# A quarter of the weighted sum of expert rows: from TensorE's diagonal matmul to GpSimd

## The chip, the core and the metric

The kernel runs on one core of one Trainium2 chip. The metric is device time in microseconds (us) of one execution. In the profile, PE is TensorE (matmuls) and PEld its weight loads, DVE is VectorE, ACT is ScalarE, POOL is GpSimd and SP is SyncE, whose queue issues plain DMAs. SBUF is the on-chip memory, PSUM the accumulators of TensorE.

## What is computed

One decoder layer on 1024 tokens of width 1024, all in float32. A mixer sublayer (projections, sliding-window attention, retention, gates, output projection, LayerNorm) gives `x1`. Then a retrieval sublayer picks for every token 8 heads x 16 experts out of 16384, each expert being one row `down` and one row `up` of 1024 numbers:

```
def block(args):                                     # 128 tokens
    xb, eb, gb = args
    down = jnp.take(expert_down, eb, axis=0)
    up = jnp.take(expert_up, eb, axis=0)
    act = jax.nn.gelu(jnp.einsum("phkd,pd->phk", down, xb), approximate=False)
    return jnp.einsum("phk,phkd->pd", gb * act, up)
...
x = layer_norm(DEEPNORM_ALPHA * x + y, ln_ffn_gain[l], ln_ffn_bias[l])
```

Each token thus needs 128 gathered pairs of rows (8 KB each), 128 dot products and a sum of 128 scaled `up` rows.

## The kernel before

Tokens go through in 4 blocks of 256, that is 2 tiles of 128 tokens, one token to a partition. A **slot** is one expert of each of the 128 tokens of a tile; a tile has 128 slots, a block 256. Slots are worked on in **groups** of two (`PAIR`), so a block has 128 groups (`GROUPS`), 64 to a tile (`TGROUPS`). For a group `g`:

- GpSimd issues two indirect DMAs (`gathers`, L332). Each brings 128 rows of 8 KB (down and up side by side), 1 MB, into one buffer of `rows`. There are 10 buffers (`RING`), so five groups can be under way. Ahead of them GpSimd waits on `up_done` until the buffers' last user (as a rule group g-5) is finished.
- VectorE (`dots`, L1016) waits for each gather to land and takes the dot product with `x1`.
- ScalarE (`weigh`) applies Gelu (L429), multiplies by the gate (L432, signalled as `gated`) and writes the two results as diagonals of 128x128 matrices into `diag` (L439). `diag` holds two groups, so L439 waits until TensorE is done with the group two back.
- TensorE (`up`, L656) multiplies the diagonal by the `up` half of the buffer. Per group these are 2 slots x 2 halves of 512 columns; the trace has two matmul records for each, so 8 per group. They add up in `acc`, in PSUM, over a tile's 128 slots, and the last signals `up_done`.

VectorE's `finish` then forms ALPHA*x1 + acc, the LayerNorm and the output. `publish` copies the new `x1n` to `x1` and lets a tile's dots begin.

Each engine runs its own instruction stream in the order written, and streams meet only by semaphores. While block b's groups run, the mixer of block b+1 is interleaved with them by `spread`, which ties the mixer's parts to the group number; in the last block there is no mixer. At the start of each block VectorE still ranks the experts of the second tile (`TAIL`), one piece after every second group, the odd ones, from group 5. The mixer's weights come over SP's queue in pairs of 1 MB: the first three pairs stay in SBUF (`KEPT` = 3), the other 32 are streamed through two buffers (`WRING`) once per block. Before the first block's groups begin, the mixer of that block runs alone.

## Time and profile before

| | |
|---|---|
| device time, median of 3 runs | 3460.09 us (3458.14 to 3460.24) |
| profiled execution, first to last instruction | span 3459.1 us |
| profiled execution, its own time | not timed apart from the span, which is 1.0 us under the median |
| PE busy | 3023.4 us (87%), 10624 matmul records |
| DVE busy | 2045.5 us (59%) |
| ACT busy | 882.6 us (26%) |
| POOL busy (issue of gathers) | 1110.7 us (32%) |
| gathered rows | 1073.81 MB of 1229.42 MB moved |

Busy shares are means over the whole span. The kernel's stages have different limits, so the stretches of the timeline have to be read one by one. "DMA share" is the mean busy share of the 16 DMA engines, and "PEclk" the granted clock of TensorE as a share of 2.4 GHz.

### The profile page before, as it was taken

Reading aid. Unit: us, or ns where it says so; the run is one execution under the profiler, and the core shown is the slowest. Engines: PE = TensorE matmul, PEld = TensorE weight load, DVE = VectorE, ACT = ScalarE, POOL = GpSimd, SP = SyncE. Lnnn points to the kernel's source line nnn. Section 1 sums busy time; section 2 is a strip of 40 time slices with the busy share of each in tenths; the row PEclk is TensorE's granted clock in tenths of the full one; section 3 lists DMA queues with packets and bytes.
Section 4 is the critical chain, followed back from the end, with each engine's and each line's share of the span. In section 5 each row is a group of like instructions: output and inputs, shape, how many; then the busy total and the mean of one; then the engine's idle time right before and its main releaser. Section 6 shows DMA issues by size and latency. Waiting matters only on the chain.

```text
span 3459.1 us, 36088 instructions
## 1 busy us (share of the span) xinstructions
PE 3023.4 (87%) x10624; PEld 1799.6 (52%) x10624; DVE 2045.5 (59%) x4817; ACT 882.6 (26%) x2952; POOL 1110.7 (32%) x1028
## 2 busy tenths in 40 slices
PE   8987689999999678999999868999999977877776
PEld 7875245666755234666665424566665523322222
DVE  2227785454377686645457778546546878655454
ACT  2001224322122222522222222432212222322222
POOL 0000433333233343323223433333233334434432
PEclk9999899999999889999999989999999988999999
DMA  4333999999989998989999998999999999999997
GB/s 160 133 122 111 416 355 389 357 355 406 374 348 372 405 359 342 397 337 392 401 351 381 396 368 350 402 355 362 405 368 363 368 386 381 408 427 427 427 427 329
DMA packets 169265, 1229.42 MB, mean 355 GB/s; under 512 B 18784, under 2 KB 18912, under 8 KB 20064
## 3 DMA queue, kind: packets, MB, share of 16 engines
q0 software_dynamic: 147456, 1073.81, 77.5%
q1 hardware_dynamic: 20448, 148.99, 10.8%
q10 hardware_dynamic: 1152, 4.19, 0.3%
q8 instruction: 88, 1.44, 0.2%
q14 instruction: 121, 0.99, 0.1%
HBM read 1222.72 MB, written 4.19 MB: 355 GB/s over the span
## 4 chain that ended last, share of the span: by engine, by line
PE 58%; DVE 19%; DMA 13%; issue 8%; ACT 2%; DVEq 1%; POOL 0%; POOLq 0%; SPq 0%; ACTq 0%
PE ps L656 28%; PE ps L515 16%; DMA rows<-rows_dram,expert 13%; DVE rows L1016 6%; PE ps L510 4%; PE ps L620 3%; PE ps L607 3%; DVE vr L700 1%; DVE pick8k L907 1%; DVE pick8k L912 1%; DVE ret L914 1%; PE ps L528 1%; PE ps L549 1%; DVE maskedT L703 1%; PE ps L641 1%
## 5 line engine op out<-in xcount | busy, mean ns | idle before, releaser
L656 PE MATMUL ps<-rows,diag 128*128 128x512 f32 x4096 | 1908.5, 617 | 355.2 <-ACT diag L439 355.0
L332 POOL DMA_INDIRECT rows<-rows_dram,expert x1024 | 1110.5, 1084 | 2315.0 <-PE ps L656 1769.0
L1016 DVE CUSTOM_DVE_ANT_0 rows<-rows,x 128x1024 f32<-128x1024 f32 x1024 | 1226.0, 1224 | 764.7 <-DMA rows<-rows_dram,expert 727.4
L656 PEld LDWEIGHTS ps<-rows,diag 128*128 128x128 f32 x4096 | 785.7, 197 | 1375.1 <-issue 873.5
L515 PE MATMUL ps<-xT,weights 128*128 128x256 f32 x2560 | 569.8, 381 | 4.5 <-DVE ret L819 3.6
L515 PEld LDWEIGHTS ps<-xT,weights 128*128 128x128 f32 x2560 | 488.2, 191 | 98.6 <-issue 35.1
L439 ACT ACTIVATE diag<-const,hact 128x128 f32<-128x128 f32 x1024 | 355.2, 394 | 643.9 <-PE ps L656 633.1
L429 ACT ACTIVATE hact<-hdot 128x2 f32<-128x2 f32 x512 | 102.5, 200 | 1200.9 <-DVE hdot L1016 1200.2
L432 ACT ACTIVATE hact<-hact,gate 128x1 f32<-128x1 f32 x1024 | 245.6, 286 | 16.7
L620 PEld LDWEIGHTS ps<-weights,merged 128*128 128x128 f32 x1024 | 116.3, 192 | 7.6 <-issue 7.6
L510 PEld LDWEIGHTS ps<-weights,xT 128*128 128x128 f32 x1024 | 116.5, 192 | 6.6 <-issue 6.6
L620 PE MATMUL ps<-weights,merged 128*128 128x128 f32 x1024 | 116.5, 275 | 1.4 <-DVE merged L843 1.4
L510 PE MATMUL ps<-weights,xT 128*128 128x128 f32 x1024 | 116.9, 275 | 0.0
L393 ACT ACTIVATE pick8k<-ps 128x512 f32<-128x512 f32 x40 | 23.9, 597 | 282.3 <-PE ps L515 221.7
L840 DVE SCALAR_TENSOR_TENSOR pick8k<-pick8k,ps 128x512 f32<-128x512 f32 x32 | 22.0, 687 | 115.5 <-PE ps L607 115.2
L1016 DVE DVE_READ_ACCUMULATOR2_ANT hdot<- 128x1 f32 x1024 | 84.2, 82 | 0.0
L515 PE MATMUL ps<-xT,kept_weights 128*128 128x256 f32 x320 | 72.9, 386 | 8.2 <-DMA kept_weights<-weights_dram 8.2
L515 PEld LDWEIGHTS ps<-xT,kept_weights 128*128 128x128 f32 x320 | 62.0, 194 | 20.8 <-DMA kept_weights<-weights_dram 8.2
L852 DVE SCALAR_TENSOR_TENSOR x1n<-x1n,ps 128x512 f32<-128x512 f32 x16 | 11.0, 688 | 100.6 <-PE ps L620 100.6
L696 DVE MAX8 maskedT<-ps 128x8 f32<-128x128 f32 x64 | 18.5, 290 | 74.5 <-ACT merged L416 73.7
L607 PE MATMUL ps<-attnT,weights 128*128 128x256 f32 x256 | 60.5, 379 | 0.9 <-ACT pick8k L403 0.9
L607 PE MATMUL ps<-pick8k,weights 128*128 128x256 f32 x256 | 60.5, 379 | 0.0
(135 smaller groups left out, 1448.3 us busy)
## 6 DMA issues: line engine op xcount, KB each, us to landing
weights<-weights_dram SPq DMA_DIRECT2D x128, 1024.0 KB, 7.9
rows<-rows_dram,expert POOLq DMA_INDIRECT x1024, 10.2
xT<-xT_dram SPq DMA_DIRECT2D x4, 1024.0 KB, 4.8
x1n<-xn_dram SPq DMA_DIRECT2D x4, 1024.0 KB, 13.4
out_dram<-x ACTq DMA_DIRECT2D x8, 512.0 KB, 8.9
kept_weights<-weights_dram SPq DMA_DIRECT2D x3, 1024.0 KB, 10.2
par<-par_dram SPq DMA_DIRECT2D x1, 2308.0 KB, 20.9
const<-const_dram SPq DMA_DIRECT2D x1, 714.0 KB, 8.2
```

The costliest lines, as they stand in the source:

```text
L332: pool.indirect_dma_start(out=rows[:, buf].rearrange("p a d -> p (a d)"), out_offset=None, in_=rows_d, in_offset=bass.IndirectOffsetOnAxis ...
L429: act.activation(hact[:, g % DEPTH, :], hdot[:, g % DEPTH, :], ACT.Gelu).then_inc(gelu_done, 1)
L432: ins = act.activation(hact[:, g % DEPTH, i:i + 1], hact[:, g % DEPTH, i:i + 1], ACT.Copy, scale=gate[:, t, s0 + i:s0 + i + 1])
L439: ins = act.activation(diag[:, g % 2, i, :], ident, ACT.Copy, scale=hact[:, g % DEPTH, i:i + 1])
L510: last = pe.matmul(o, xT[:, k, t * P:t * P + P], w[:, u, k, :], start=k == 0, stop=k == KD - 1)
L515: last = pe.matmul(bank[:, u * NT:u * NT + NT], w[:, u, k, :], xT[:, k, :], start=k == 0, stop=k == KD - 1)
L528: last = pe.matmul(bank[:, j * NT:(j + 1) * NT], qT[half, 2 * i + j, c * P:c * P + P], kT[half, c:c + 2, :].rearrange("p a n -> p (a n)"), ...
L549: last = pe.matmul(bank[half], v[:, c + k, half], probsT[:, k, :], start=k == 0, stop=k == 1)
L607: last = pe.matmul(bank[:, side * NT:side * NT + NT], w[:, m % 2, side * 4 + k, :], src[:, k, :], start=k == 0, stop=k == 3)
L620: last = pe.matmul(o, merged[:, k, t * P:t * P + P], w[:, u, k, :], start=k == 0, stop=k == KD - 1)
L656: last = pe.matmul(acc[:, t, n * 512:n * 512 + 512], diag[:, g % 2, i, :], rows[:, buf, 1, n * 512:n * 512 + 512], start=s0 + i == 0, stop ...
L1016: ins = dve.tensor_tensor_reduce(rows[:, buf, 0, :], rows[:, buf, 0, :], x1[:, t, :], 1.0, 0.0, ALU.mult, ALU.add, hdot[:, g % DEPTH, i:i ...
```

## The change

Every group with g % 4 == 1 (`ON_POOL`) no longer goes to TensorE. ScalarE writes no diagonal for it. GpSimd instead, in a new function `add`, scales both `up` halves in place by the two weights (two tensor_scalar on 128x1024), then adds each to `total` (two tensor_tensor on 128x1024), a new tile in SBUF with 1024 numbers for every token of the block. `total` starts as ALPHA*x1n, written by one more VectorE instruction behind `publish`, and `finish` adds `acc` to it. GpSimd does the work for group g-4 (`POOL_LAG`) ahead of the gathers of group g. A buffer that such a group used is free when its second addition is done (`total_step`). To make room in SBUF, `KEPT` goes from 3 to 2, so 33 weight pairs are streamed per block.

```
+ON_POOL = [g for g in range(GROUPS) if g % 4 == 1]
+ON_TENSOR = [g for g in range(GROUPS) if g % 4 != 1]
+POOL_LAG = 4
...
-KEPT = 3
+KEPT = 2
...
             n = max([m for m in range(g) if PLACE[m] == PLACE[g]], default=None)
             if n is None:
-                return at(b, GROUPS, max(m for m in range(GROUPS) if PLACE[m] == PLACE[g]) + 1 - GROUPS) if started(b) else None
-            return at(b, GROUPS, n + 1)
+                if not started(b):
+                    return None
+                b, n = b - 1, max(m for m in range(GROUPS) if PLACE[m] == PLACE[g])
+            return (total_step[n // TGROUPS], on_pool(b, n)) if n in ON_POOL else (up_done, on_tensor(b, n))
...
+            def add(b, g):
+
+                if g not in ON_POOL:
+                    return
+                t, first = g // TGROUPS, on_pool(b, g) - PAIR
+                if g % TGROUPS == 1:
+                    pool.wait_ge(published, at(b, TILES, t + 1))
+                pool.wait_ge(gated, at(b, GROUPS, g + 1))
+                settle(pool)
+                for i in range(PAIR):
+                    up = rows[:, buffer(g, i), 1, :]
+                    pool.tensor_scalar(up, up, hact[:, g % DEPTH, i:i + 1], None, ALU.mult).then_inc(up_scaled, 1)
+                for i in range(PAIR):
+                    pool.wait_ge(up_scaled, at(b, len(ON_POOL) * PAIR, ON_POOL.index(g) * PAIR + PAIR))
+                    pool.wait_ge(total_step[t], first + i)
+                    pool.tensor_tensor(total[:, t, :], total[:, t, :], rows[:, buffer(g, i), 1, :],
+                                       ALU.add).then_inc(total_step[t], 1)
...
+                    if g >= POOL_LAG:
+                        add(b, g - POOL_LAG)
+                    elif started(b):
+                        add(b - 1, g - POOL_LAG + GROUPS)
                     if used_before(b, g) is not None:
-                        pool.wait_ge(up_done, used_before(b, g))
+                        let_go, value = used_before(b, g)
+                        pool.wait_ge(let_go, value)
                         settle(pool)
...
+            for g in range(GROUPS - POOL_LAG, GROUPS):
+                add(BLOCKS - 1, g)
...
                 act.wait_ge(dots_done, at(b, GROUPS, g + 1))
+                if g - DEPTH in ON_POOL:
+                    act.wait_ge(total_step[(g - DEPTH) // TGROUPS], on_pool(b, g - DEPTH))
+                elif g - DEPTH + GROUPS in ON_POOL and started(b):
+                    act.wait_ge(total_step[TILES - 1], on_pool(b - 1, g - DEPTH + GROUPS))
                 act.activation(hact[:, g % DEPTH, :], hdot[:, g % DEPTH, :], ACT.Gelu).then_inc(gelu_done, 1)
...
+                if g in ON_POOL:
+                    return
+                n = ON_TENSOR.index(g)
                 act.wait_ge(gated, at(b, GROUPS, g + 1))
-                if g > 1 or started(b):
-                    act.wait_ge(up_done, at(b, GROUPS, g - 1))
+                if n > 1 or started(b):
+                    act.wait_ge(up_done, at(b, len(ON_TENSOR), n - 1))
                 for i in range(PAIR):
-                    ins = act.activation(diag[:, g % 2, i, :], ident, ACT.Copy, scale=hact[:, g % DEPTH, i:i + 1])
+                    ins = act.activation(diag[:, n % 2, i, :], ident, ACT.Copy, scale=hact[:, g % DEPTH, i:i + 1])
                 ins.then_inc(diag_ready, 1)
...
             def up(b, g):
 
+                if g in ON_POOL:
+                    return
...
-                pe.wait_ge(diag_ready, at(b, GROUPS, g + 1))
+                pe.wait_ge(diag_ready, on_tensor(b, g))
                 for i in range(PAIR):
                     buf = buffer(g, i)
                     for n in range(2):
-                        last = pe.matmul(acc[:, t, n * 512:n * 512 + 512], diag[:, g % 2, i, :],
+                        last = pe.matmul(acc[:, t, n * 512:n * 512 + 512], diag[:, ON_TENSOR.index(g) % 2, i, :],
                                          rows[:, buf, 1, n * 512:n * 512 + 512],
                                          start=s0 + i == 0, stop=s0 + i == SLOTS - 1, skip_group_check=True)
...
                 dve.tensor_copy(x1[:, t, :], x1n[:, t, :]).then_inc(published, 1)
+                dve.tensor_scalar(total[:, t, :], x1n[:, t, :], ALPHA, None, ALU.mult).then_inc(total_step[t], 1)
...
-                dve.wait_ge(up_done, at(b, GROUPS, TGROUPS * (t + 1)))
-                dve.scalar_tensor_tensor(out=out, in0=out, scalar=ALPHA, in1=acc[:, t, :],
-                                         op0=ALU.mult, op1=ALU.add).then_inc(acc_read, 1)
+                dve.wait_ge(up_done, on_tensor(b, TGROUPS * (t + 1) - 1))
+                dve.wait_ge(total_step[t], on_pool(b, TGROUPS * (t + 1) - 1))
+                dve.tensor_tensor(out, total[:, t, :], acc[:, t, :], ALU.add).then_inc(acc_read, 1)
```

How the streams move. GpSimd's stream, before, in the code of the first block: four groups, with the semaphores waited for (an indirect DMA is one "DMA rows" row, and two of them are one group):

```order
L332 DMA rows<-rows_dram,expert 128x2048 [waits up_done]
L332 DMA rows<-rows_dram,expert 128x2048
L332 DMA rows<-rows_dram,expert 128x2048 [waits up_done]
L332 DMA rows<-rows_dram,expert 128x2048
L332 DMA rows<-rows_dram,expert 128x2048 [waits up_done]
L332 DMA rows<-rows_dram,expert 128x2048
L332 DMA rows<-rows_dram,expert 128x2048 [waits up_done]
L332 DMA rows<-rows_dram,expert 128x2048
```

And four groups of the same stream now:

```order
L351 TENSOR_SCALAR rows<-rows,hact 128x1024 [waits gated]
L351 TENSOR_SCALAR rows<-rows,hact 128x1024
L355 TENSOR_TENSOR total<-total,rows 128x1024 [waits total_step0,up_scaled] x2
L373 DMA rows<-rows_dram,expert 128x2048 [waits up_done]
L373 DMA rows<-rows_dram,expert 128x2048
L373 DMA rows<-rows_dram,expert 128x2048 [waits total_step0]
L373 DMA rows<-rows_dram,expert 128x2048
L373 DMA rows<-rows_dram,expert 128x2048 [waits up_done]
L373 DMA rows<-rows_dram,expert 128x2048
L373 DMA rows<-rows_dram,expert 128x2048 [waits up_done]
L373 DMA rows<-rows_dram,expert 128x2048
```

Four compute instructions now stand in GpSimd's stream ahead of every fourth pair of gathers, behind a wait on `gated`. The pair that follows reuses the buffers of a TensorE group (`up_done`), the next one those just added up (`total_step0`).

TensorE's stream inside the loop, before, around the attention of the next block (L656 is one group of the weighted sum, four matmuls as written; the other rows belong to the mixer):

```order
L656 MATMUL ps<-rows,diag 128x512 x4
L525 REGISTER_ALU
L528 MATMUL ps<-kT,merged 128x256 x2
L525 REGISTER_ALU
L528 MATMUL ps<-kT,merged 128x256 x2
L652 REGISTER_ALU
L656 MATMUL ps<-rows,diag 128x512 x4
L652 REGISTER_ALU
L656 MATMUL ps<-rows,diag 128x512 x4
L515 MATMUL ps<-xT,weights 128x256 x16
L652 REGISTER_ALU
L656 MATMUL ps<-rows,diag 128x512 x4
```

And the same place now, where L708 is the group's line:

```order
L708 MATMUL ps<-rows,diag 128x512 x4
L575 REGISTER_ALU
L578 MATMUL ps<-kT,merged 128x256 x2
L575 REGISTER_ALU
L578 MATMUL ps<-kT,merged 128x256 x2
L704 REGISTER_ALU
L708 MATMUL ps<-rows,diag 128x512 x4
L538 REGISTER_ALU
L565 MATMUL ps<-xT,weights 128x256 x16
L704 REGISTER_ALU
L708 MATMUL ps<-rows,diag 128x512 x4
```

From the first L528 shown to the projection's 16 matmuls (L515, now L565) there were two groups and is now one; the mixer's own rows are the same.

## Rows read from the trace of the kernel before

**Rows 1.** Stretches: length; PE, PEld, DVE, ACT, POOL busy (instructions); PEclk, DMA share, GB/s

```profile
343.00:500.00 157.00, 108.38 (x229) 46.49 (x230) 122.94 (x339) 37.38 (x132) 65.16 (x60) 0.86 0.96 391
500.00:950.00 450.00, 445.91 (x1812) 290.78 (x1811) 229.31 (x462) 128.94 (x420) 146.10 (x134) 1.00 0.94 372
950.00:1120.00 170.00, 159.56 (x547) 99.10 (x546) 124.76 (x335) 43.79 (x150) 57.39 (x52) 0.96 0.92 359
1120.00:1330.00 210.00, 154.94 (x335) 67.36 (x334) 163.29 (x422) 51.75 (x180) 82.60 (x71) 0.86 0.93 376
1330.00:1750.00 420.00, 416.45 (x1646) 269.68 (x1645) 214.16 (x435) 123.71 (x400) 136.74 (x128) 1.00 0.95 376
1750.00:1900.00 150.00, 139.56 (x547) 90.44 (x546) 101.21 (x256) 35.88 (x123) 46.68 (x44) 0.98 0.94 368
1900.00:2150.00 250.00, 193.14 (x483) 92.46 (x482) 197.75 (x519) 63.71 (x223) 99.70 (x87) 0.91 0.93 375
2150.00:2570.00 420.00, 416.60 (x1667) 270.94 (x1667) 210.99 (x429) 122.47 (x395) 134.61 (x128) 1.00 0.94 376
2570.00:2750.00 180.00, 169.54 (x629) 108.15 (x628) 130.66 (x338) 44.80 (x154) 58.30 (x54) 0.98 0.95 372
2750.00:2960.00 210.00, 156.48 (x317) 64.62 (x316) 167.94 (x439) 54.57 (x191) 86.77 (x76) 0.88 0.94 377
2960.00:3420.00 460.00, 348.20 (x753) 136.09 (x753) 239.32 (x400) 132.25 (x473) 193.54 (x189) 1.00 1.01 426
```

**Rows 2.** Chain of work in the mixer of block 1: start, length, what

```profile
...
1504.27 6.87 PE ps L656 x16
...
1511.14 7.14 PE ps L510 x64
...
```

**Rows 3.** One 50 us stretch of block 1, columns as in group 1

```profile
1650.00:1700.00 50.00, 50.00 (x175) 32.94 (x174) 20.54 (x34) 11.07 (x39) 16.86 (x16) 1.00 1.00 410
```

**Rows 4.** Costliest groups, the GpSimd one: busy, mean ns, idle before

```profile
L332 POOL DMA_INDIRECT rows<-rows_dram,expert x1024 | 1110.5, 1084 | 2315.0 <-PE ps L656 1769.0 <-DVE expert L917 343.1 <-issue 202.8
```

**Rows 5.** Last block, one group in order of time: start, length, engine, line, [idle before]

```profile
3003.48 0.94 POOL L332 DMA_INDIRECT rows<-rows_dram,expert  x1 [2.66 <-PE ps L656]
...
3004.72 0.99 POOL L332 DMA_INDIRECT rows<-rows_dram,expert  x1 [0.30 <-issue]
...
3006.02 1.23 DVE L1016 CUSTOM_DVE_ANT_0 rows<-rows,x 128x1024 f32<-128x1024 f32 x1 [1.11 <-DMA rows<-rows_dram,expert]
...
3008.03 0.69 ACT L439 ACTIVATE diag<-const,hact 128x128 f32<-128x128 f32 x2
...
3008.39 0.94 POOL L332 DMA_INDIRECT rows<-rows_dram,expert  x1 [2.68 <-PE ps L656]
...
3008.78 3.70 PE L656 MATMUL ps<-rows,diag 128*128 128x512 f32 x8 [1.20 <-ACT diag L439]
```

**Rows 6.** First block, a gather issued behind running dots

```profile
401.74 1.22 DVE L1016 CUSTOM_DVE_ANT_0 rows<-rows,x 128x1024 f32<-128x1024 f32 x1
401.78 1.99 POOL L332 DMA_INDIRECT rows<-rows_dram,expert  x1 [0.30 <-issue]
...
402.88 0.08 DVE L1016 DVE_READ_ACCUMULATOR2_ANT hdot<- 128x1 f32 x1
```

**Rows 7.** The first gather of all, with empty DMA queues

```profile
343.60 1.07 POOL L332 DMA_INDIRECT rows<-rows_dram,expert  x1 [343.14 <-DVE expert L917]
...
349.25 1.22 DVE L1016 CUSTOM_DVE_ANT_0 rows<-rows,x 128x1024 f32<-128x1024 f32 x1 [3.54 <-DMA rows<-rows_dram,expert]
```

**Rows 8.** VectorE at 128x1024: a copy, and a two-input tensor_tensor (ns min/median/max)

```profile
L969 DVE COPY x<-x1n x8: 687/692/718, 345.0 to 2972.7; 128x1024 f32<-128x1024 f32 x8
...
L912 DVE TENSOR_TENSOR pick8k<-pick8k,ret x32: 1224/1224/1226, 282.9 to 2952.8; 128x1024 f32<-128x1024 f32 x32
```

**Rows 9.** TensorE in the first mixer: start, length, what

```profile
17.23 13.98 PE L515 MATMUL ps<-xT,kept_weights 128*128 128x256 f32 x64
...
43.89 7.17 PE L515 MATMUL ps<-xT,weights 128*128 128x256 f32 x32
```

More of the change, by code:

```diff
@@ L42 @@
 DEPTH = 4
+TOTAL_STEPS = 1 + PAIR * (TGROUPS // 4)
 _ROUNDS = -(-GROUPS // (RING // PAIR))
@@ L196, in build @@
         x1 = sb("x1", [P, TILES, D])
+        total = sb("total", [P, TILES, D])
         hdot = sb("hdot", [P, DEPTH, PAIR])
@@ L221, in build @@
         up_done, acc_read = sem("up_done"), sem("acc_read")
+        up_scaled = sem("up_scaled")
+        total_step = [sem(f"total_step{t}") for t in range(TILES)]
         out_ready, stored = sem("out_ready"), sem("stored")
@@ L260, in arrived, with on_tensor, on_pool @@
             return at(b, 16 * PLACE.count(PLACE[g]), 16 * PLACE[:g + 1].count(PLACE[g]))
+        def on_tensor(b, g):
+            return at(b, len(ON_TENSOR), sum(n <= g for n in ON_TENSOR))
+        def on_pool(b, g):
+            t = g // TGROUPS
+            return at(b, TOTAL_STEPS, 1 + PAIR * sum(n // TGROUPS == t and n <= g for n in ON_POOL))
         def used_before(b, g):
@@ L936, in mixer @@
                         if started(b):
-                            dve.wait_ge(diag_ready, at(b - 1, GROUPS, TGROUPS * (t + 1)))
+                            dve.wait_ge(gated, at(b - 1, GROUPS, TGROUPS * (t + 1)))
                         dve.tensor_tensor(gate[:, t, :].rearrange("p (h k) -> p h k", h=PH), topv[:, :, :],
```

## The prediction

> **What bounds the kernel now.** I read the 3459.1 us span by stretches first, cut where TensorE's load changes [rows 1]. The first 343 us hold no groups of expert rows and are not shown. Four kinds follow; GpSimd's instruction counts give the groups (two gathers each), and I reckon in rounds of four groups, since the change repeats every four.
>
> *Full* (500 to 950, 1330 to 1750, 2150 to 2570: 1290 us): TensorE is busy 1279 of 1290 us at full clock. 390 gathers are 48.75 rounds, 26.5 us each. The chain of work runs through TensorE alone, groups and mixer pieces in turn; 16 matmul records, two groups, take 6.87 us, so a group costs 3.44 us [rows 2]. But DMA is nearly full too: share 0.94 or 0.95, 372 to 376 GB/s [rows 1], and where the share reached 1.00 beside a full TensorE it moved 410 GB/s [rows 3].
>
> *Query* (950 to 1120, 1750 to 1900, 2570 to 2750: 500 us): 150 gathers, 18.75 rounds of 26.7 us; TensorE busy 94%, VectorE 71%.
>
> *Early* (343 to 500, 1120 to 1330, 1900 to 2150, 2750 to 2960: 827 us): 294 gathers, 36.75 rounds of 22.5 us. VectorE, ranking, is busy 79%, TensorE 74%, DMA 0.93 to 0.96: no one is full.
>
> *Last* (2960 to 3420, no mixer: 460 us): 189 gathers, 23.6 rounds of 19.5 us. DMA share 1.01 at 426 GB/s, TensorE 76%: DMA alone is the limit. A group's gather is issued 4.9 us behind the last one's [rows 5].
>
> So TensorE's relief can pay in 1790 us only, and what it makes GpSimd do is paid everywhere, since GpSimd's stream also issues every gather.
>
> **The change part by part.** *TensorE and ScalarE lose* a group per round: 3.44 us of TensorE and two diagonals, 0.69 us of ScalarE [rows 5], which is no limit anywhere. In the full stretches a round could fall to 26.5 - 3.44 = 23.0 us by TensorE. By DMA the same bytes at 410 instead of 375 GB/s take 26.5 x 375 / 410 = 24.2. I take 24.5, a little short of the DMA floor, since transfers still come in bursts: -2.0 x 48.75 = -96 us. In the query stretches VectorE's and ScalarE's chains stand between the matmuls, so I take half of TensorE's part, -1.6 x 18.75 = -30 us (bounds 0 and -64).
>
> *GpSimd gains* four instructions per round. The trace has no such instruction on GpSimd. VectorE at the same 128x1024 takes 0.69 us for a copy and 1.22 for a two-input operation [rows 8]. Low end: GpSimd as fast, 2 x 0.69 + 2 x 1.22 = 3.8 us. High end: twice the two-input row, 2.45 us each, and each held up by a whole dot of 1.22 us: 14.7 us. That dots hold GpSimd up is seen on gathers: one issued at 401.78, 0.04 us behind the start of a dot, took 1.99 us and ended 0.9 us after that dot's result was read at 402.88, where a free one takes 0.94 [rows 6, 5]; the mean of all 1024 is 1.08 [rows 4]. I take one 1.22 row per input read, 1.22 for a scaling and 2.45 for an addition, 7.4 us, as the operations differ from VectorE's rows only in engine, and 2.5 us of waiting (two of four behind a dot, between none and four). Together an `add` of 9.9 us. The Trainium skill (GPSIMD Engine Reference, "Performance versus the Vector engine") gives 4497 ns for a two-input addition of 2048 float32 numbers on GpSimd. An estimate from it is 2.25 us for 1024, which, at 60 us for each microsecond of `add` (below), would make the sum 24 us lower; no row here shows such an addition.
>
> In the *last* stretch GpSimd then works 8 gathers x (1.02 + 0.30 to the next) = 10.6 us [rows 1, 5] plus 9.9 = 20.5 us a round against 19.5. The dependent loop agrees. Gathers of group p+4 stand behind `add` of p in the stream. The first gather of a pair has its data used 5.65 us after issue with empty queues [rows 7], the second 2.45 later at the pace of this stretch; then a dot 1.23, 0.78 to the diagonal or, now, the addition [rows 5], then 9.9: 20.0 us. So +1.0 x 23.6 = +24 us.
>
> In the *early* stretches GpSimd needs 8 x (1.14 + 0.30) + 9.9 = 21.4 us of 22.5, so it fits, but its 7.4 us of work holds dots up. Dots fill 9.8 of 22.5 us, so 7.4 x 0.43 = 3.2 us of it falls on them; VectorE idles 4.8 us a round and takes most of that. I take +0.9 x 36.75 = +33 us (bounds 0 and 3.2 a round).
>
> *The new wait*: `add` waits for `gated` of p at the head of GpSimd's stream. Queued behind it are the gathers of p+4 to p+7, and VectorE's dots wait for those. In the full stretches ScalarE reaches `gated` of p once TensorE has done p-3, two groups ahead of TensorE's own turn, which covers the `add`; without that cover each round pays up to 9.9 us less the DMA backlog. ScalarE's Gelu of p+4 also waits for `add` of p, but the gathers of p+4 come later than that anyway.
>
> *One pair of weights more is streamed* in each later block: 1.05 MB at 410 GB/s, 2.6 us; three blocks, mostly beside a full DMA, +6 (bounds 0 and 8). In the first block the third pair's matmuls begin before 31.2 us and end there, which frees the buffer for a load needed at 43.89 [rows 9]; 12.7 us cover it, and the 2.6 us of its bytes are what would show without them. *The start of `total`* adds a copy-like 0.69 us [rows 8] on VectorE per tile, 8 in all, between `publish` and the dots: +3 (0 to 5.6). `finish` swaps one instruction for another of its shape. The very last `add`, of group 125, lies beside two later groups' dots and matmuls; uncovered it would be 9.9 us once.
>
> Sum against the profiled execution: -96 - 30 + 24 + 33 + 6 + 3 = -60, 3459.1 - 60 = 3399; the median of the runs lies 1.0 above that execution's span, so **3400 us**. All low ends (`add` 3.8, no loss, full stretches at 24.2, query -64: -176) give 3284. All high ends (`add` 14.7: last +137, early +136, full -34, query -15, rest +9) give 3693.
>
> **The rivals.** (a) *GpSimd and dots alternate strictly.* Every instruction of `add` meets the dot that its forerunner held up: three dots, 7.4 + 3.7 = 11.1 us. For it speaks the gather that waited out a dot [rows 6], against it that the mean gather lost only 0.15 us [rows 4]. Last 21.7 a round, +52; early +1.6, +59; the gains stay: -6, 3454 us. The Trainium skill (SBUF — State Buffer, "Who interferes with whom") says that a VectorE instruction with two SBUF inputs and a GpSimd instruction that reads SBUF exclude each other, and that the second fully blocks. By that rule the alternation would hold for whole instructions, and the waiting gather agrees, with its 1.99 us.
>
> (b) *GpSimd's queue becomes the bound*, slower: every instruction waits for a dot, `add` 12.3. Last 22.9 a round, +80; early +2.2, +81; half the gains, -63; +9: +107, 3567 us. Each microsecond of `add` costs 23.6 + 36.75 = 60 us, so from an `add` of about 10.9 us on the change loses.
>
> (c) *DMA was the bound in the full stretches*, so nothing is gained there and only the costs stay: +24 + 33 + 9, 3526 us. Share 0.94 and 426 GB/s without the mixer speak for some of it, TensorE's unbroken busy time against it.
>
> (d) *`add` hides*: its instructions run back to back, 7.4 us. Last 18.0 of 19.5, no loss; early +15: 3358 us.
>
> **How the numbers follow.** Forecast 0.38, (a) 0.20, (b) 0.17, (c) 0.08, (d) 0.17. Within 0.2% (7 us) counts as no change, about what a measurement of this kernel can tell. Faster: forecast, (d) and a third of (a), 0.62; same: 0.09, from (a); slower: (b), (c) and the rest of (a), 0.29. The forecast's own range is 3340 to 3450. The range 3310 to 3570 reaches from beyond (d) to (b).
>
> **What would show it.** Full stretches' rounds near 24.5 us with DMA share near 1.0; last stretch's rounds near 20.5 with GpSimd nearly without idle time and DMA below 426 GB/s; `add` spans of about 9.9 us from first scaling to last addition, and dots stretched or late by up to 2.45 us. I am wrong if an addition takes over 3 us, if the full stretches keep 26 us a round, or if gathers wait for `gated` where TensorE was full.

## Result and profile after

The changed kernel takes 3835.19 us (median of 4 runs, 3826.76 to 3841.18) against 3459.40 us (3458.14 to 3460.24) of the kernel before: a ratio of 1.108, 95% interval 1.106 to 1.111. The forecast of 3400 us and its range up to 3570 us are both missed, on the slow side.

The page of the profile after (busy share by engine; the chain by engine; the costliest groups: busy, mean ns of one, idle before):

```profile
span 3824.9 us, 34814 instructions
...
PE 2770.3 (72%) x9600; PEld 1685.2 (44%) x9600; DVE 2513.8 (66%) x4825; ACT 801.6 (21%) x2696; POOL 2717.6 (71%) x1540
...
POOL 22%; DVE 20%; issue 16%; PE 16%; DMA 15%; ACT 2%; DVEq 0%; POOLq 0%; ACTq 0%
...
L1069 DVE CUSTOM_DVE_ANT_0 rows<-rows,x 128x1024 f32<-128x1024 f32 x1024 | 1608.1, 1596 | 912.1 <-DMA rows<-rows_dram,expert 884.1
L373 POOL DMA_INDIRECT rows<-rows_dram,expert x1024 | 1216.4, 1188 | 930.0 <-DVE expert L969 342.1
...
L351 POOL TENSOR_SCALAR rows<-rows,hact 128x1024 f32<-128x1024 f32 x256 | 792.5, 3104 | 135.7 <-ACT hact L479 129.4
L355 POOL TENSOR_TENSOR total<-total,rows 128x1024 f32<-128x1024 f32 x256 | 708.5, 2768 | 26.6 <-POOL rows L351 1.0
```

TensorE did lose its work (2770 us busy against 3023 us), but GpSimd went from 1111 to 2718 us and now has the largest share of the chain. Its idle time behind TensorE in front of gathers was 1769 us [rows 4]; in the changed kernel it is 306 us. The four operations of `add` are 1501 us of GpSimd. VectorE's dots, which nobody edited, went from 1224 ns and 1226 us in all to 1596 ns and 1608 us.

Where in a block it happens: groups 0 to 32, 32 to 96 and 96 to 127 of block 1 and 36 to 124 of block 3, cut by their gathers. The first row answers to the early stretches [rows 1], the second to the full, the third to the query, the fourth to the last (columns as in group 1):

```profile
1208.00:1434.00 226.00, 130.04 (x268) 58.77 (x269) 183.32 (x389) 43.47 (x155) 178.43 (x97) 0.75 0.79 317
1434.00:1867.00 433.00, 382.43 (x1543) 253.96 (x1542) 261.35 (x423) 108.80 (x354) 334.28 (x193) 0.94 0.90 363
1867.00:2101.00 234.00, 172.84 (x593) 108.38 (x591) 176.52 (x393) 49.81 (x167) 166.88 (x96) 0.89 0.84 334
3228.00:3770.00 542.00, 295.75 (x528) 115.94 (x528) 308.00 (x371) 105.85 (x396) 476.00 (x264) 0.77 0.85 342
```

No stretch is faster than before. The last one is the plainest: DMA fell from 426 to 342 GB/s while GpSimd was busy 476 of 542 us. What GpSimd waited for in that stretch (us in total, times, longest):

```profile
POOL rows L373 <- issue: 45.8, 150, 0.3
POOL rows L351 <- ACT hact L479: 9.3, 19, 1.5
POOL rows L373 <- POOL total L355: 4.1, 22, 0.8
POOL rows L373 <- PE ps L708: 2.0, 4, 1.1
```

476 us of work and 50 us of gaps behind its own instructions are 526 of 542 us; only 11 us are waits for another engine. So GpSimd is the bound there. TensorE's granted clock, 0.77 in that stretch as a mean over its two levels (1.2 and 2.4 GHz), is not: GpSimd waited for TensorE 2.0 us in all. One round of it in order of time (start, length, what, idle before):

```profile
3304.78 6.66 POOL L351 TENSOR_SCALAR rows<-rows,hact 128x1024 f32<-128x1024 f32 x2 [0.15 <-ACT hact L479]
3305.18 1.80 DVE L1069 CUSTOM_DVE_ANT_0 rows<-rows,x 128x1024 f32<-128x1024 f32 x1 [1.35 <-DMA rows<-rows_dram,expert]
...
3307.51 1.23 DVE L1069 CUSTOM_DVE_ANT_0 rows<-rows,x 128x1024 f32<-128x1024 f32 x1 [0.53 <-DMA rows<-rows_dram,expert]
...
3311.53 5.63 POOL L355 TENSOR_TENSOR total<-total,rows 128x1024 f32<-128x1024 f32 x2
...
3312.42 2.53 DVE L1069 CUSTOM_DVE_ANT_0 rows<-rows,x 128x1024 f32<-128x1024 f32 x1 [1.10 <-DMA rows<-rows_dram,expert]
...
3315.00 3.25 DVE L1069 CUSTOM_DVE_ANT_0 rows<-rows,x 128x1024 f32<-128x1024 f32 x1
...
3317.31 1.82 POOL L373 DMA_INDIRECT rows<-rows_dram,expert  x1 [0.16 <-POOL total L355]
...
3323.97 1.23 DVE L1069 CUSTOM_DVE_ANT_0 rows<-rows,x 128x1024 f32<-128x1024 f32 x1 [4.58 <-DMA rows<-rows_dram,expert]
...
3329.02 6.71 POOL L351 TENSOR_SCALAR rows<-rows,hact 128x1024 f32<-128x1024 f32 x2 [0.15 <-ACT hact L479]
```

An `add` runs from 3304.78 to 3317.16: 12.4 us, not 9.9 (the mean is 12.3 in this stretch and 11.9 over the execution). The next begins 24.24 us later. No gather is issued during it, so VectorE later sits idle 4.58 us for data. Two dots beside the additions take 2.53 and 3.25 us. Of the two shown beside the scalings one takes 1.80 and one the usual 1.23; the second began 0.10 us before a scaling, and it was that scaling which took longer, 3.83 us (the two shown as one line of 6.66 us are 2.84 and 3.83). All scalings, additions and dots of the execution (ns min/median/max):

```profile
L351 POOL TENSOR_SCALAR rows<-rows,hact x256: 2832/2854/4889, 359.7 to 3800.6; 128x1024 f32<-128x1024 f32 x128
...
L355 POOL TENSOR_TENSOR total<-total,rows x256: 2337/2716/3385, 366.4 to 3807.0; 128x1024 f32<-128x1024 f32 x128
...
L1069 DVE CUSTOM_DVE_ANT_0 rows<-rows,x x1024: 1210/1225/3418, 348.6 to 3805.4; 128x1024 f32<-128x1024 f32 x171
```

At their shortest, two scalings and two additions take 10.3 us of GpSimd, at their mean 11.7. The difference, 1.4 us, is what holding up costs GpSimd; the other 0.2 us of the mean `add` lie between instructions.

Who held up whom can be read from starts and ends in this trace. All 187 dots that began while an addition ran ended 1.08 to 1.15 us after that addition's end, however early in it they began; all 143 additions that began under a dot with more than 0.08 us to run ended 2.19 to 2.26 us after that dot's end. So a dot and an addition take turns as whole instructions. A scaling holds a dot up only in its first microsecond: of the 169 dots that began later in one, 154 took no more than 1.25 us. A scaling that begins under a dot mostly waits for it too: 47 of 64 such ended about 2.7 us after the dot. Of the 381 us by which the dots are longer than 1.224 us each, 324 belong to dots that began inside an addition.

For all kernels below, the microseconds of a round of four groups, from the starts of the gathers (last less first, divided by the rounds between; columns 2 to 4 are means over blocks 1 and 2, the last two are block 3):

| kernel | groups 0-32 (ranking) | 32-96 (full) | 96-127 (query) | block 3, 0-32 (ranking) | block 3, 36-124 (last) |
|---|---|---|---|---|---|
| before | 23.6 | 26.3 | 26.0 | 21.4 | 19.8 |
| after | 28.1 | 27.0 | 29.9 | 26.6 | 24.7 |
| e1_kept2 | 23.5 | 26.4 | 26.5 | 21.3 | 19.7 |
| e2_narrow | 23.6 | 23.9 | 25.7 | 21.8 | 19.8 |
| e6_eighth | 25.7 | 25.6 | 29.4 | 23.9 | 22.3 |
| e5_behind | 27.0 | 26.5 | 29.5 | 25.8 | 23.6 |
| e7_eighth_behind | 25.1 | 26.4 | 28.0 | 23.1 | 21.0 |
| e9_writes | 24.9 | 25.7 | 27.8 | 23.2 | 22.7 |
| e3_act_scales | 24.9 | 25.1 | 26.5 | 23.2 | 20.1 |
| e8_act_behind | 26.2 | 24.9 | 27.8 | 24.2 | 20.1 |
| e10_act_writes | 23.6 | 24.4 | 25.7 | 22.1 | 19.7 |
| e11_act_middle | 23.5 | 24.9 | 26.5 | 21.1 | 20.1 |

Every kernel has some 32 rounds of ranking, 48 full, 23 of query and 24 last. The excess of the changed kernel over the one before is then 32 x 4.7 + 48 x 0.7 + 23 x 3.9 + 24 x 4.9 = 391 us. That is a little much, as block 0, not in the table, loses less. Summed over all blocks, the gathers of the two traces stand 144 us (ranking), 24 (full), 89 (query) and 124 (last) further apart; with 14 us less elsewhere this is the 366 us between the two profiled spans.

TensorE's granted clock fell too: in the full stretch 0.94 against 1.00, in the query stretch 0.89 against 0.96 to 0.98 [rows 1]. One place of the full stretch (start, length, what, idle before):

```profile
1485.47 3.75 PE L578 MATMUL ps<-kT,merged 64*128 64x256 f32 x8 [5.06 <-issue]
1490.61 6.14 PE L708 MATMUL ps<-rows,diag 128*128 128x512 f32 x8 [1.39 <-ACT diag L489]
```

Behind 5.06 us without a matmul the granted clock is 0.50 (1.2 GHz) from 1486 to 1495 us, and the eight matmuls of a group take 6.14 us; sixteen take 6.87 at full clock [rows 2]. This group stands on the chain of the stretch that ended last, so slower matmuls behind longer waits are some part of the loss; how much, no run here separates.

### The profile page after: what moved, and what is told of

Read it like the earlier page. It is cut to its first block, busy times and chain, and to the rows that moved or that the text cites. A ratio compares the mean times of both kernels' runs of the same rounds, so it can differ in the third digit from the quotient of the medians.

```text
span 3824.9 us, 34814 instructions
## 1 busy us (share of the span) xinstructions
PE 2770.3 (72%) x9600; PEld 1685.2 (44%) x9600; DVE 2513.8 (66%) x4825; ACT 801.6 (21%) x2696; POOL 2717.6 (71%) x1540
## 4 chain that ended last, share of the span: by engine, by line
POOL 22%; DVE 20%; issue 16%; PE 16%; DMA 15%; ACT 2%; DVEq 0%; POOLq 0%; ACTq 0%
DMA rows<-rows_dram,expert 15%; DVE rows L1069 9%; PE ps L708 8%; POOL total L355 8%; POOL rows L373 7%; POOL rows L351 6%; PE ps L565 3%; PE ps L670 2%; DVE vr L752 1%; PE ps L560 1%; DVE pick8k L964 1%; PE ps L657 1%; DVE pick8k L959 1%; DVE ret L966 1%; DVE pick8k L763 1%
## 5 line engine op out<-in xcount | busy, mean ns | idle before, releaser
L708 PE MATMUL ps<-rows,diag 128*128 128x512 f32 x3072 | 1614.3, 679 | 840.1 <-ACT diag L489 839.8
L1069 DVE CUSTOM_DVE_ANT_0 rows<-rows,x 128x1024 f32<-128x1024 f32 x1024 | 1608.1, 1596 | 912.1 <-DMA rows<-rows_dram,expert 884.1
L373 POOL DMA_INDIRECT rows<-rows_dram,expert x1024 | 1216.4, 1188 | 930.0 <-DVE expert L969 342.1
L708 PEld LDWEIGHTS ps<-rows,diag 128*128 128x128 f32 x3072 | 649.1, 219 | 1717.2 <-ACT diag L489 986.9
L351 POOL TENSOR_SCALAR rows<-rows,hact 128x1024 f32<-128x1024 f32 x256 | 792.5, 3104 | 135.7 <-ACT hact L479 129.4
L355 POOL TENSOR_TENSOR total<-total,rows 128x1024 f32<-128x1024 f32 x256 | 708.5, 2768 | 26.6 <-POOL rows L351 1.0
L565 PE MATMUL ps<-xT,weights 128*128 128x256 f32 x2688 | 602.4, 383 | 13.4 <-DVE ret L871 12.5
L565 PEld LDWEIGHTS ps<-xT,weights 128*128 128x128 f32 x2688 | 515.9, 192 | 114.1 <-issue 35.6
L489 ACT ACTIVATE diag<-const,hact 128x128 f32<-128x128 f32 x768 | 266.5, 394 | 89.3 <-PE ps L708 56.7
L670 PE MATMUL ps<-weights,merged 128*128 128x128 f32 x1024 | 119.9, 280 | 10.9 <-DVE merged L895 10.9
L670 PEld LDWEIGHTS ps<-weights,merged 128*128 128x128 f32 x1024 | 119.1, 196 | 18.0 <-DVE merged L895 11.9
L691 PE MATMUL ps<-keys,attnT 128*128 128x128 f32 x256 | 45.2, 331 | 73.4 <-ACT attnT L389 72.7
L691 PEld LDWEIGHTS ps<-keys,attnT 128*128 128x128 f32 x256 | 39.1, 232 | 88.0 <-ACT attnT L389 66.8
L892 DVE SCALAR_TENSOR_TENSOR pick8k<-pick8k,ps 128x512 f32<-128x512 f32 x32 | 21.8, 682 | 77.6 <-PE ps L657 77.6
L657 PEld LDWEIGHTS ps<-attnT,weights 128*128 128x128 f32 x256 | 51.6, 203 | 34.0 <-ACT pick8k L446 17.7
```

The source lines that it names most:

```text
L351: pool.tensor_scalar(up, up, hact[:, g % DEPTH, i:i + 1], None, ALU.mult).then_inc(up_scaled, 1)
L355: pool.tensor_tensor(total[:, t, :], total[:, t, :], rows[:, buffer(g, i), 1, :], ALU.add).then_inc(total_step[t], 1)
L373: pool.indirect_dma_start(out=rows[:, buf].rearrange("p a d -> p (a d)"), out_offset=None, in_=rows_d, in_offset=bass.IndirectOffsetOnAxis ...
L489: ins = act.activation(diag[:, n % 2, i, :], ident, ACT.Copy, scale=hact[:, g % DEPTH, i:i + 1])
L565: last = pe.matmul(bank[:, u * NT:u * NT + NT], w[:, u, k, :], xT[:, k, :], start=k == 0, stop=k == KD - 1)
L657: last = pe.matmul(bank[:, side * NT:side * NT + NT], w[:, m % 2, side * 4 + k, :], src[:, k, :], start=k == 0, stop=k == 3)
```

## The experiments

**e1_kept2**: the kernel before, with one weight pair more streamed.

```diff
-KEPT = 3
+KEPT = 2
```

> The kernel before with only KEPT = 2, so that one more pair of weights is streamed per block. All three theories (work: GpSimd's instructions for a round of four groups take longer than the round; order: gathers stand behind the add and its wait on gated; port: GpSimd's reads hold VectorE's dots up) expect no more than the 0 to 8 us of the prediction's term, 3459 to 3467 us. Over 3480 would mean that the smaller store of weights is part of the loss.

Measured: 3464.68 us against 3462.17, ratio 0.9998 [0.9984, 1.0012]. The extra pair costs nothing that can be measured (the interval is -6 to +4 us); this part of the change is cleared.

**e2_narrow**: the changed kernel with every wait, signal and place in the streams, and GpSimd's four operations on 8 of 1024 columns; the rest of those groups' rows is left out of the sum.

```diff
-up = rows[:, buffer(g, i), 1, :]
+up = rows[:, buffer(g, i), 1, 0:8]
...
-pool.tensor_tensor(total[:, t, :], total[:, t, :], rows[:, buffer(g, i), 1, :],
+pool.tensor_tensor(total[:, t, 0:8], total[:, t, 0:8], rows[:, buffer(g, i), 1, 0:8],
```

> The changed kernel with its four GpSimd instructions on 8 columns instead of 1024; every wait and the order of the stream stay, and the rest of those groups' rows is left out of the sum. Work: an add shrinks from some 12.5 us to about 1 us, nothing is lost and TensorE's relief stays, 3320 to 3380 us. Port: the same, since nothing long is read. Order: the wait for gated at the head of the stream stays, so most of the loss stays, over 3600 us.

Measured: 3336.03 us (3334.48 to 3342.12), ratio 0.963 [0.961, 0.965]. Its GpSimd operations (ns min/median/max):

```profile
L351 POOL TENSOR_SCALAR rows<-rows,hact x256: 295/306/2352, 358.8 to 3306.4; 128x8 f32<-128x8 f32 x128
L355 POOL TENSOR_TENSOR total<-total,rows x256: 199/200/1287, 360.5 to 3308.0; 128x8 f32<-128x8 f32 x128
```

And two of its stretches, the full one of block 1 and the last (columns as in group 1):

```profile
1294.00:1677.00 383.00, 368.37 (x1545) 247.92 (x1544) 208.89 (x423) 108.77 (x355) 168.38 (x193) 0.98 0.99 411
2847.00:3283.00 436.00, 287.46 (x529) 115.31 (x528) 226.64 (x372) 105.84 (x396) 242.07 (x265) 0.82 1.01 426
```

So the order and the waits, `gated` among them, cost nothing by themselves, and TensorE's relief is worth 3462 - 3336 = 126 us. The full stretches reach DMA share 0.99 and 411 GB/s. Everything the change loses therefore comes with the length of the GpSimd work: the time it takes in its stream, and what it holds up or slows meanwhile.

**e6_eighth**: the changed kernel with every eighth group on GpSimd, half the work.

```diff
-ON_POOL = [g for g in range(GROUPS) if g % 4 == 1]
-ON_TENSOR = [g for g in range(GROUPS) if g % 4 != 1]
+ON_POOL = [g for g in range(GROUPS) if g % 8 == 1]
+ON_TENSOR = [g for g in range(GROUPS) if g % 8 != 1]
```

> The changed kernel with every eighth group on GpSimd. Work: 16 gathers of 1.35 us and one add of 12.5 us are 34 us in eight groups that take 39 us in the last stretch and over 44 elsewhere, so GpSimd is no limit; half of TensorE's relief, 3400 to 3460 us. Order: half as many stops of the same length, half of the loss, about 3640 us. Port: half as much reading, half of the loss, about 3640 us.

Measured: 3628.72 us, ratio 1.047 [1.044, 1.049]. A full queue of GpSimd alone can't be the cause, since here it isn't full. Its last stretch:

```profile
3079.00:3571.00 492.00, 333.25 (x616) 131.48 (x616) 269.84 (x373) 114.09 (x420) 334.51 (x221) 0.85 0.91 377
```

What GpSimd waited for in it (us in total, times, longest):

```profile
POOL rows L373 <- PE ps L708: 86.7, 30, 6.9
POOL rows L373 <- issue: 43.9, 136, 2.1
POOL rows L351 <- ACT hact L479: 25.2, 10, 4.0
POOL rows L373 <- POOL total L355: 1.7, 11, 0.2
```

GpSimd waits 112 of 492 us for other engines, and a round still takes 22.3 us against 19.8. An explanation that fits is the pause: an `add` stops the gathers for about 12 us, and with five groups of buffers that may not be made up before the next one. The next two runs try it.

**e5_behind** and **e7_eighth_behind**: e5 is the changed kernel, e7 is e6_eighth, each with an `add` placed one pair of gathers later, directly ahead of the pair that needs its buffers.

```diff
+ADD_AT = {p: add_ahead_of(p) for p in ON_POOL}
...
-                    if g >= POOL_LAG:
-                        add(b, g - POOL_LAG)
-                    elif started(b):
-                        add(b - 1, g - POOL_LAG + GROUPS)
+                    for p, n in ADD_AT.items():
+                        if n == g + GROUPS and started(b):
+                            add(b - 1, p)
+                        elif n == g:
+                            add(b, p)
```

> The changed kernel with each add moved one pair of gathers later in GpSimd's stream, right ahead of the pair that reuses its own buffers, so that one group more is on its way while the add runs. Stop (each add stands in front of gathers longer than the DMA backlog lasts, 4.8 us a round in the last stretch): one more group is 4.9 us of transfer, the loss is gone, about 3400 us. Full (at every fourth group GpSimd has no idle time left, 24.3 us a round): nothing to gain, 3750 to 3835 us. Port (GpSimd's reads slow the dots): unchanged, 3835 us.

> Every eighth group on GpSimd, with the add one pair later as in e5. GpSimd is busy about half of the time here. Stop: the 5 us a stop seen with every eighth group are covered by the one more group, so 3400 to 3440 us with half of TensorE's relief. Port: the reading is the same as with every eighth group, so unchanged, about 3630 us.

Measured: e5 3757.87 us, ratio 1.086 [1.084, 1.088]; e7 3583.99 us, 1.036 [1.032, 1.040]. One more pair ahead of the pause gives back 77 and 45 us. In e5 a part of that goes with shorter dots, 1546 ns in the mean against 1596; in e7 they hardly changed (1399 against 1409). In e7's last stretch a round falls from 22.3 to 21.0 us, so the pause does matter there, but neither kernel comes near the one before. So the pause alone isn't the cause either.

**e9_writes**: the changed kernel, GpSimd's four operations replaced by four writes of constants that read nothing and last about as long; the groups on GpSimd are left out of the sum (`settle` raises a semaphore of the kernel's own).

```diff
-pool.tensor_scalar(up, up, hact[:, g % DEPTH, i:i + 1], None, ALU.mult).then_inc(up_scaled, 1)
+pool.memset(rows[:, buffer(g, i), :, :], 0.0).then_inc(up_scaled, 1)
...
-pool.tensor_tensor(total[:, t, :], total[:, t, :], rows[:, buffer(g, i), 1, :],
-                   ALU.add).then_inc(total_step[t], 1)
+settle(pool)
+pool.memset(rows[:, buffer(g, 0):buffer(g, 0) + 2, :, :], 0.0).then_inc(total_step[t], 1)
```

> The changed kernel with GpSimd's four instructions replaced by writes of zeros of together 12288 numbers a partition, with the same waits and place in the stream; those groups' rows are left out of the sum. GpSimd reads nothing. If an add then takes about 10 to 12 us: stop and full expect 3700 to 3850 us; port expects dots of 1.22 us and most of the loss gone, under 3550 us.

Measured: 3577.90 us (3575.90 to 3586.86), ratio 1.034 [1.032, 1.037], between the ranges that were expected. The writes and the dots (ns min/median/max):

```profile
L350 POOL MEMSET rows<- x256: 1800/1806/1941, 359.5 to 3550.6; 128x2048 f32 x128
L355 POOL MEMSET rows<- x256: 3512/3512/3857, 363.2 to 3556.2; 128x4096 f32 x128
L1068 DVE CUSTOM_DVE_ANT_0 rows<-rows,x x1024: 1206/1225/1297, 348.5 to 3556.4; 128x1024 f32<-128x1024 f32 x171
```

A piece of the last stretch (columns as in group 1), and one `add` of it in order of time:

```profile
3050.00:3500.00 450.00, 262.59 (x480) 105.27 (x480) 206.05 (x335) 95.58 (x357) 378.21 (x237) 0.78 0.93 369
```

```profile
3207.43 3.55 POOL L350 MEMSET rows<- 128x2048 f32 x2
3211.15 7.17 POOL L355 MEMSET rows<- 128x4096 f32 x2 [0.18 <-POOL rows L350]
...
3229.76 3.55 POOL L350 MEMSET rows<- 128x2048 f32 x2 [1.30 <-ACT hact L478]
```

The four writes are 10.6 us, the shortest scalings and additions 10.3, so this is the work of `add` with nothing held up: no dot is longer than 1.30 us. The program still loses 3578 - 3336 = 242 us to e2_narrow, by the time that GpSimd's work takes in its stream, with nothing held up. In this last stretch GpSimd is busy 378 of 450 us and spends most of the rest in the gaps behind its own instructions, as in the changed kernel. The other 3835 - 3578 = 257 us come only with the operations that read: dots at 1596 instead of 1225 ns, and an `add` of 11.9 us in the mean instead of 10.9.

**e3_act_scales**: the changed kernel with the scalings moved to ScalarE; GpSimd only adds.

```diff
-                    up = rows[:, buffer(g, i), 1, :]
-                    pool.tensor_scalar(up, up, hact[:, g % DEPTH, i:i + 1], None, ALU.mult).then_inc(up_scaled, 1)
...
+                        up = rows[:, buffer(g, i), 1, :]
+                        act.activation(up, up, ACT.Copy, scale=hact[:, g % DEPTH, i:i + 1]).then_inc(up_scaled, 1)
```

> The changed kernel with the two scalings on ScalarE (two activations on 128x1024 in place), so that GpSimd only adds. Work: an add of 5.6 us, GpSimd needs 10.6 + 5.6 = 16.2 us of a last-stretch round of 19.5 and about 17 of the others, so the loss is gone and TensorE's relief stays: 3340 to 3400 us. Order: the add still stands ahead of the gathers and ends about as late as the scalings allow, over 3650 us. Port: the two additions held dots up most (2.5 and 3.2 us against 1.8 beside a scaling), so over half of the loss stays, about 3650 us.

Measured: 3443.32 us (3438.03 to 3455.01), ratio 0.994 [0.992, 0.996], again between the ranges expected: more is gained than order or port said, less than work said. Scalings on ScalarE, additions on GpSimd, and the dots (busy, mean ns, idle before):

```profile
L479 ACT ACTIVATE rows<-rows,hact 128x1024 f32<-128x1024 f32 x256 | 280.0, 1141 | 4.2
...
L352 POOL TENSOR_TENSOR total<-total,rows 128x1024 f32<-128x1024 f32 x256 | 695.7, 2718 | 172.4 <-ACT rows L479 150.3
...
L1065 DVE CUSTOM_DVE_ANT_0 rows<-rows,x 128x1024 f32<-128x1024 f32 x1024 | 1447.3, 1443 | 661.6 <-DMA rows<-rows_dram,expert 629.2
```

Taking the scalings off GpSimd wins 392 of the 499 us between the changed kernel and e2_narrow. With them goes ScalarE's wait on `total_step` ahead of Gelu, but ScalarE shows no wait for GpSimd in the changed kernel's trace. The last stretch is back at 20.1 us a round. The dots are still long (1443 ns), and the ranking stretches still 1.3 to 1.8 us a round above before.

**e8_act_behind**: e3_act_scales with the additions one pair of gathers later, by the edit of e5_behind.

```diff
+                    for p, n in ADD_AT.items():
+                        if n == g + GROUPS and started(b):
+                            add(b - 1, p)
+                        elif n == g:
+                            add(b, p)
```

> Scalings on ScalarE as in e3, and the add one pair later. Stop: what is left of the loss in e3 against e2, 107 us, goes, 3340 to 3380 us, faster than both kernels. Port: dots stand behind the two additions as before, unchanged at about 3440 us.

Measured: 3507.57 us, ratio 1.013 [1.011, 1.015]: 64 us worse than e3, where the stop theory expected a gain and the port theory no change. Its dots (busy, mean ns, idle before):

```profile
L1077 DVE CUSTOM_DVE_ANT_0 rows<-rows,x 128x1024 f32<-128x1024 f32 x1024 | 1590.5, 1587 | 582.4 <-DMA rows<-rows_dram,expert 551.2
```

The dots take 143 us more than in e3: 185 of them begin inside an addition, 159 in e3. So in the later place the additions meet more dots, and GpSimd waits longer for TensorE in front of its gathers (902 us in all against 718). If the shorter pause gave anything back, it was less than this costs; the two were not separated.

**e10_act_writes**: e3_act_scales with the two additions replaced by two writes of together 5.3 us; the groups on GpSimd are left out of the sum.

```diff
-pool.tensor_tensor(total[:, t, :], total[:, t, :], rows[:, buffer(g, i), 1, :],
-                   ALU.add).then_inc(total_step[t], 1)
+settle(pool)
+pool.memset(rows[:, buffer(g, 0):buffer(g, 0) + i + 1, :, :], 0.0).then_inc(total_step[t], 1)
```

> e3 (scalings on ScalarE) with GpSimd's two additions replaced by two writes of zeros, 2048 and 4096 numbers a partition, 5.3 us by the lengths seen in e9 (1.81 and 3.51 us) against two additions of 2.72; these groups' rows are left out of the sum. Length (an add of over 5 us in front of the gathers still costs): unchanged, about 3440 us. Port (VectorE's dots are held up while GpSimd reads): the 107 us that e3 lies above e2 mostly go, 3340 to 3370 us.

Measured: 3366.52 us (3362.03 to 3373.29), ratio 0.972 [0.970, 0.973]. The dots (busy, mean ns, idle before):

```profile
L1063 DVE CUSTOM_DVE_ANT_0 rows<-rows,x 128x1024 f32<-128x1024 f32 x1024 | 1231.2, 1226 | 871.6 <-DMA rows<-rows_dram,expert 841.1
```

Without GpSimd's reads the dots are at 1226 ns and the ranking stretches of blocks 1 and 2 at 23.6 us, as before (block 3: 22.1 against 21.4). So of the 107 us by which e3 lies above e2_narrow, 77 are reads held against dots; the other 30 (ScalarE's scalings and 5.3 us of GpSimd a round) were not separated.

**e12_const_scale**: the changed kernel with the scalings by the constant 0.5; the weights of those groups are left out.

```diff
-pool.tensor_scalar(up, up, hact[:, g % DEPTH, i:i + 1], None, ALU.mult).then_inc(up_scaled, 1)
+pool.tensor_scalar(up, up, 0.5, None, ALU.mult).then_inc(up_scaled, 1)
```

> The changed kernel with the scalings by a constant 0.5 instead of a value per partition, so that the weights of those groups are wrong; the rest is unchanged. If fetching the value per partition makes a scaling of 1024 numbers cost 2.83 us at its shortest, it falls to about 1.2 and an add to about 9 us: near 3600 us. If the scaling itself has this price, 2.8 us again and about 3835 us.

Measured: 3819.17 us, one run. The scalings (ns min/median/max):

```profile
L351 POOL TENSOR_SCALAR rows<-rows x256: 2757/2784/3836, 359.2 to 3793.1; 128x1024 f32<-128x1024 f32 x128
```

At the shortest 2.76 instead of 2.83 us: the price is that of the scaling itself, not of fetching a weight for each partition.

**e11_act_middle**: e3_act_scales, with only groups 44 to 107 of a block's fourths on GpSimd, clear of the ranking.

```diff
-ON_POOL = [g for g in range(GROUPS) if g % 4 == 1]
-ON_TENSOR = [g for g in range(GROUPS) if g % 4 != 1]
+ON_POOL = [g for g in range(GROUPS) if g % 4 == 1 and 44 <= g < 108]
+ON_TENSOR = [g for g in range(GROUPS) if g not in ON_POOL]
```

> e3 with every fourth group on GpSimd only from group 44 to 107, where TensorE was full; the groups of the ranking and the query stretches stay with TensorE. By the times of e3 between its gathers the stretch of groups 48 to 111 gains 24 us in each of three blocks and loses 7 in the last: about 3395 us. If GpSimd's work is paid for later, wherever it lies (dots held up now are a debt at the next stretch), no better than e3's 3443.

Measured: 3402.38 us (3400.29 to 3407.88) against 3465.40, ratio 0.982 [0.980, 0.983]. Its full stretch in block 1 (columns as in group 1):

```profile
1315.00:1712.00 397.00, 380.73 (x1576) 253.76 (x1576) 238.21 (x425) 142.11 (x396) 211.53 (x153) 0.98 0.97 399
```

This version computes the whole sum and is 1.8% faster than the kernel before: the full stretches keep over half of TensorE's relief (24.9 us a round against 26.3; e2_narrow has 23.9), and the ranking stretches are back at 23.5 and 21.1.

## Why the prediction was wrong

**Two steps failed: the price of a scaling, and taking `add` to cost nothing in the full and query stretches.**

*The price.* "One 1.22 row per input read, 1.22 for a scaling" was taken because the operations "differ from VectorE's rows only in engine". A scaling on GpSimd takes 2.83 us at the shortest and 3.10 in the mean, more than an addition (2.34 and 2.77, where 2.45 was taken). So `add` is 12.4 us in the last stretch, past the 10.9 from which the prediction itself said that the change loses, and near the 12.3 of rival (b), though by longer work and not by waits. The 2.5 us of waiting were not too little: the holding up is 1.4. But by the prediction's own 60 us for each microsecond, 2.5 us more of `add` give only +90 us instead of -60, about 3550 us. The price alone is 150 of the 435 us by which the forecast missed.

*The cover.* The sum charged `add` in the last and early stretches alone. In the full stretches the place of `gated`, two groups ahead of TensorE's own turn, was to cover it; for the query stretches no reason was given. Together these two were to gain 126 us and lost 113 (24 and 89). That is 239 of the other 285 us.

The Trainium skill (GPSIMD Engine Reference, "Engine selection") says of elementwise work on GpSimd that two-input operations are about 2 times slower than on VectorE and that "1-input is roughly line-rate". The addition agrees, 2.34 us against 1.22 on VectorE [rows 8]; the scaling does not, 2.83 us, and the measurement decides.

**Rival (b), GpSimd's queue as the bound, is what happened in the last stretch.** That GpSimd's stream is full holds (526 of 542 us there are its own); that every instruction of `add` waits for a dot, and the price of 3567 us, do not. It had 22.9 us a round in the last stretch; the round is 24.7. Beside an `add` of 12.4 us the rest of a round is 12.3 us (in e9_writes 10.9, from 3207.43 to 3218.32, and 11.8), more than the 10.6 reckoned for eight gathers: a gather takes 1.19 us in the mean of the execution, where 1.02 was reckoned, and the waits of 0.5 us a round come on top.

**"Each microsecond of `add` costs 60 us" was too small a law.** It counted the last and the early rounds and let the full and query stretches keep their gains. Stretch by stretch, with the outcome from the traces:

- *Full*: the relief forecast, 24.5 us a round, is real; e2_narrow has 23.9. But the price of the work isn't hidden there: e9_writes has 25.7 and the changed kernel 27.0. Forecast -96 us, outcome +24, and with 27.0 us a round in blocks 1 and 2 one of the prediction's own signs of being wrong. What the prediction took to be covered was the wait on `gated`; the pause of about 12 us in the gathers that comes after it was not.
- *Query*: forecast -30; e2_narrow shows only 0.3 us a round, some 7 us, and the changed kernel loses 3.9 a round, +89. Without reads (e9_writes) it loses 1.8. How the rest divides between the reads and TensorE's lower clock was not separated.
- *Early*: forecast +33 with VectorE's idle time taking most of it; outcome 4.7 a round in blocks 1 to 3, +144 with block 0. Without reads (e9_writes) it is 1.3 to 1.8. The rest comes with the reads, in the stretches in which VectorE has the ranking to do as well. The chain of the changed kernel in block 1's, shares by line:

```profile
by line: DVE rows L1069 25.5%; issue 23.7%; DMA rows<-rows_dram,expert 10.0%; PE ps L708 9.0%; DVE vr L752 4.1%; PE ps L565 3.1%; DVE pick8k L964 2.3%; DVE maskedT L755 2.2%; DVE ret L758 1.8%; DVE maskedT L748 1.8%; DVE pick8k L763 1.7%; D
```

  Here the dots lead the chain, not GpSimd: VectorE's work, lengthened by GpSimd's reads, is the largest part of it.
- *Last*: forecast +24, outcome +124.

**What held.** `KEPT` costs nothing (e1; +6 forecast). The wait on `gated` and the new order cost nothing by themselves (e2). Dots and GpSimd's reads do hold each other up, and a dot takes up to 2.2 us longer (3.42 at the longest; up to 2.45 forecast). Additions above 3 us (up to 3.39), named as a sign of being wrong, are in the trace too: 113 of these 114 began under a running dot.

The Trainium skill (SBUF — State Buffer, "Who interferes with whom") says that a VectorE instruction with two SBUF inputs contends with a GpSimd instruction that reads SBUF and not with one that only writes, and calls the shared ports "an exclusive lock". e9_writes agrees, its longest dot 1.30 us. The additions agree as whole instructions (a dot begun in one ends 1.08 to 1.15 us after it). The scalings do not agree as whole instructions, as dots begun after their first microsecond mostly took the usual time, and the measurement decides.

Rival (a) had the turns of dot and addition right, but its 3454 us rested on the same price of a scaling and the same law, and the holding up came to 1.4 us of `add`, not 3.7. Rival (c) is out: with the GpSimd work gone the full stretches do gain. Rival (d) had the four instructions back to back, which is nearly so, but at 10.3 us instead of 7.4; `add` isn't hidden anywhere.

**The sum as measured**, against e2_narrow: relief -126; GpSimd's 10.6 us of work a round, nothing held up, +242; reads held against dots, both ways, +257; together +373 of 376. The +242 holds at least two effects, a full queue in the last stretch and the pause in the gathers (e6_eighth, e7_eighth_behind), and TensorE's lower clock may have a part in both sums; how they divide stays open.

## What to carry to other kernels

Price work for an engine by that engine's own rows, or measure a single instruction first: here the one-input operation, taken to be the cheap one, was the dear one. When an engine's stream also feeds everyone else (here all gathers), every microsecond put into it can become a pause for the whole loop, and a read there can lengthen another engine's two-input instructions as well. Put the moved work only where the relieved engine is the bound, and split it so that no one stream takes it all, as e11_act_middle does.

## What the runs showed of the hardware

- On GpSimd a scaling of 1024 float32 numbers a partition in place takes 2.83 us, an addition of two such operands 2.34 us, a write of constants 1.81 us for 2048 numbers and 3.51 us for 4096. ScalarE does the same scaling in 1.14 us.
- With 8 numbers instead of 1024 a scaling takes 0.30 us and an addition 0.20 us at the least, so nearly all of the price goes with the size.
- A dot of 1.22 us (two inputs in SBUF) and an addition on GpSimd took turns as whole instructions: all 187 dots begun inside an addition ended 1.08 to 1.15 us after it, at most 3.42 us long. Begun more than 1.0 us into a scaling, 154 of 169 dots took no more than 1.25 us. Beside writes no dot took more than 1.30 us.
